# A second layer with an interleaved order of its own: 60 steps of the top-k search, instead of 40, ahead of the delta rule

## What was changed

The number of B hops in the third stage becomes a pair, 40 for the first layer and 60 for the second, and a list of names is woven for each layer. With 60, the second layer's fourth stage has 51 hops of B in place of 71. `advance` takes the layer and uses its list. All four engines that walk the lanes use it; no instruction is added or removed.

```diff
-        B_A = 40
+        B_A = (40, 60)
         G_D = 92
-        order = weave(D=DH) + weave(D=I_HOPS, I=I_HOPS) + weave(D=D_I, A=A_HOPS, B=B_A) + \
-            weave(D=D_HOPS - D_A, G=G_D, B=B_HOPS - B_A) + weave(G=G_HOPS - G_D, T=T_HOPS) + weave(S=S_HOPS)
-
-        def advance(lanes):
+        orders = [weave(D=DH) + weave(D=I_HOPS, I=I_HOPS) + weave(D=D_I, A=A_HOPS, B=b) +
+                  weave(D=D_HOPS - D_A, G=G_D, B=B_HOPS - b) + weave(G=G_HOPS - G_D, T=T_HOPS) + weave(S=S_HOPS) for b in B_A]
+
+        def advance(l, lanes):
 
             lanes = dict(lanes)
-            for name in order:
+            for name in orders[l]:
                 if name in lanes:
                     next(lanes[name])
@@ (in each of SyncE, TensorE, ScalarE and VectorE)
-                advance(lanes)
+                advance(l, lanes)
```

More of the change, by code:

```diff
@@ L1937, in att_act @@
                         yield
-                advance(dict(D=proj_act(), I=index_act(), B=bisect_act(), G=gdn_act(), S=ssd_act(), T=att_act()))
+                advance(l, dict(D=proj_act(), I=index_act(), B=bisect_act(), G=gdn_act(), S=ssd_act(), T=att_act()))
                 def square2(c, n):
```

## The program it belongs to

```python
for l in range(DEPTH):                       # 2 layers
    h = rms_norm(x, norm1_g) * (1 + scale1) + shift1
    u = h @ w_in                             # split into the heads' inputs
    gdn_out = gdn_mixer(...)                 # conv, chunks of 64, triangular solve, state
    score = einsum(relu(qi . ki), wi)        # indexer
    _, sel = lax.top_k(score, 256)           # per query
    att = softmax(q . k[sel]) @ v[sel]
    ssm_out = ssd_mixer(...)
    x = x + gate1 * (concat(gdn_out, att, ssm_out) @ w_out)
    x = x + gate2 * conv_ffn(x)
```

## Where the time went without the edit

| | |
|---|---|
| time, median of 3 | 4184.43 us (4180.91 to 4187.42) |
| profiled execution, its own time | 4182.27 us |
| its span in the trace | 4179.8 us |
| mean granted clock of TensorE, share of full | 0.978 |
| TensorE busy | 3958.8 us (95%) |
| VectorE busy | 2237.8 us (54%) |
| ScalarE busy | 1082.9 us (26%) |

### One profiled run, no edit

One profiled execution on the slowest core, in us unless ns is written; L12 is line 12 of the kernel. 1 busy time (PEld: TensorE's weight loads), 2 busy tenths in 40 slices (PEclk: granted clock), 3 DMA queues, 4 the chain that ended last, 5 costly groups with the idle time before them and its releaser, 6 DMA issues.

```text
span 4179.8 us, 54686 instructions
## 1 busy us (share of the span) xinstructions
PE 3958.8 (95%) x21234; PEld 2221.1 (53%) x21264; DVE 2237.8 (54%) x4580; ACT 1082.9 (26%) x2250; POOL 66.7 (2%) x124
## 2 busy tenths in 40 slices
PE   6999998889999999999999999979899999999997
PEld 3545554567555555545555455546675555555553
DVE  3256667546355444554542576674463554445446
ACT  2246553334210000000022465524341100000001
POOL 0000000000000000000000000000000000000000
PEclk9999999999999999999999999989999999999998
DMA  6234111323322231120132121122323111101111
GB/s 226 75 129 141 46 57 44 114 90 126 106 76 91 95 118 61 41 86 31 42 119 82 50 78 50 59 80 106 112 74 121 36 41 41 41 31 67 60 36 61
DMA packets 128066, 327.94 MB, mean 78 GB/s; under 512 B 10816, under 2 KB 61696, under 8 KB 121280
## 3 DMA queue, kind: packets, MB, share of 16 engines
q1 hardware_dynamic: 107968, 268.79, 18.5%
q0 software_dynamic: 9792, 35.86, 2.2%
q10 hardware_dynamic: 10048, 19.80, 1.6%
HBM read 261.42 MB, written 54.47 MB: 76 GB/s over the span
## 4 chain that ended last, share of the span: by engine, by line
PE 80%; DVE 11%; DVEq 3%; ACT 2%; issue 2%; ACTq 1%; DMA 0%; SPq 0%
PE PS L1407 36%; PE PS L867 11%; PE PS L1151 5%; PE PS L1430 4%; DVE big L2048 3%; PE PS L852 2%; DVE big L2051 2%; DVE big L2227 2%; PE PS L976 2%; PE PS L1318 2%; PE PS L1500 1%; DVE hT L2051 1%; PE PS L801 1%; PE PS L1338 1%; PE PS L905 1%
## 5 line engine op out<-in xcount | busy, mean ns | idle before, releaser
L867 PE MATMUL PS<-hT,ring 128*128 128x512 f32 (+1 forms) x2304 | 831.9, 505 | 2.7 <-ACTq L1726 2.7
L867 PEld LDWEIGHTS PS<-hT,ring 128*128 128x128 f32 x2304 | 366.5, 193 | 319.2 <-issue 302.8
L1407 PE MATMUL PS<-hT,ring 128*128 128x512 f32 x832 | 367.5, 593 | 5.6 <-issue 5.6
L1407 PE MATMUL PS<-xT 128*128 128x512 f32 x704 | 309.9, 592 | 3.4 <-DVEq L2804 2.7
L1407 PE MATMUL PS<-hT,xT 128*128 128x512 f32 x704 | 310.8, 594 | 0.0
L1407 PEld LDWEIGHTS PS<-hT,ring 128*128 128x128 f32 x832 | 157.1, 190 | 205.1 <-issue 204.9
L1760 ACT ACTIVATE big<-xT,tk 128x896 bf16<-128x896 f32 (+2 forms) x192 | 231.7, 1207 | 55.4 <-DVEq L2244 43.7
L2227 DVE TENSOR_SCALAR_CACHE_REDUCE big<-xT,tk 128x384 bf16<-128x384 f32 (+5 forms) x262 | 215.1, 821 | 25.8 <-issue 0.5
L1151 PE MATMUL PS<-big,ring 128*128 128x512 f32 x512 | 227.0, 592 | 0.0
L1407 PEld LDWEIGHTS PS<-xT 128*128 128x128 f32 x704 | 133.5, 190 | 172.8 <-issue 167.7
L1571 ACT ACTIVATE big<-big 128x1152 f32<-128x1152 f32 x72 | 83.8, 1163 | 543.5 <-DVEq L2987 529.6
(11 more groups left out here) (393 smaller groups left out, 5307.5 us busy)
## 6 DMA issues: line engine op xcount, KB each, us to landing
big<-in_w_ada SPq DMA_DIRECT2D x80, 512.0 KB, 6.1
ring<-in_w_in SPq DMA_DIRECT2D x54, 512.0 KB, 3.6
scr<-big POOLq DMA_DIRECT2D x40, 576.0 KB, 3.1
ring<-in_w_gate SPq DMA_DIRECT2D x44, 512.0 KB, 3.6
ring<-in_w_up SPq DMA_DIRECT2D x44, 512.0 KB, 4.5
ring<-in_w_out SPq DMA_DIRECT2D x32, 512.0 KB, 3.5
hT<-in_kcache SPq DMA_DIRECT2D x16, 1024.0 KB, 6.5
hT<-in_vcache SPq DMA_DIRECT2D x16, 1024.0 KB, 7.0
```

What stands on the lines that cost most here:

```text
L867: x = mm(PS[:, o:o + m], w[:, k, :], hT[:, k, c0:c0 + m], start=(k == 0), stop=(k == KT - 1))
L1407: i = mm(bank(b), w[:, k, :], x[:, k, :], start=(k == 0), stop=(k == n - 1))
```

## On the chip

Run time went up by 0.75%.

The changed kernel takes 4216.85 us against 4185.93 us of before in the same comparison: a ratio of 1.0075 (95% interval 1.006 to 1.0089), 31 us slower. The forecast was 4195 us, 4175 to 4215: right in direction, too small in size, and the time lies just above the range. Each of the two medians is over four executions of which one fell into a much slower state (8195.78 us before, 6997.02 us after); the ratio is taken from the three others, whose medians are 4184.43 and 4216.05 us.

What follows compares the result with a forecast made beforehand. The prediction took VectorE's work in program order to pace the fuller stretch, with TensorE unable to run ahead. A 28 us loss there minus 17 us gained later made +11 us: 4195 us, range 4175 to 4215.

Steps and rivals of the forecast that it cites:

- The cost of the fuller stretch: Second layer's projection tiles beside the search: 6.7 more rounds lose about 28 us, 18 us early and 10 us later.
- the forecast added 5.3 us: First ten rounds, over 3.4 tiles of that stretch: a whole extra round, 5.3 us a tile, 18 us.
- it had 20.8: Later rounds there cost about 4.6 us, so a tile becomes 20.8 us: 10 us over 3.4 tiles.
- VectorE's work in the program's order as the pace: Same stretch: lane order leaves VectorE's gaps unusable; of 17.94 us, two rounds take 10.7, the tile's work and waits 7.2.
- TensorE can't run ahead: Same stretch: ScalarE empties TensorE's banks in the same order as it counts; no separate size given.
- the gain in the later stretch: Delta rule's stretch, losing 6.7 rounds, with masks over more hops: 17 us of waits and lower clock go.
- the waits that it counted: TensorE's three longest waits for VectorE in the delta rule's stretch: 11.0, 7.0 and 5.6 us, 23.6 us together.

## Afterwards

### Why the forecast had the direction and missed the size

The kernel became 31 us slower because 6.7 rounds of the top-k search were moved into a stretch of the second layer that had no room for them: the stretch grew from 109.1 to 139.4 us, 30.3 us, and the later stretch that was relieved gave nothing back in sum. This later stretch is the delta rule's, told here in four pieces from the first matmul of one of its token groups to that of the next: together 455.9 us before and 456.6 us after.

- **The cost of the fuller stretch was forecast at 28 us and measured at 30.3 us.** Right in size. Among the first ten rounds, a projection tile and its rounds took 23.7 us in place of 17.94, where the forecast added 5.3 us; behind them 21.8 us, where it had 20.8. (For these later tiles it set the full 17.94 us against the 20.8, although about half of them already held shorter rounds before; by its own terms an estimate of the sum is then about 31 us.) With 50 steps instead of 60 the stretch took 120.9 us, so the first ten steps that are added cost 11.8 us.
- **The reason given for it was half right, and so the nearness of the size is in part luck.** The forecast took VectorE's work in the program's order as the pace. With 22.6 us of VectorE's counting left out in this stretch it became only 7.5 us shorter, and with 21.2 us of ScalarE's counting left out instead, 7.6 us. VectorE was busy for 107.49 and ScalarE for 99.89 of 139.4 us. A round ends when both have counted; VectorE then settles the bit and makes the next candidate, and only then does ScalarE go on. The projection tile's convolution taps stand on VectorE in one round of the three, and ScalarE's evacuations and activations of the tile are spread over all three, so each round lasts as long as its slower engine (5.4, 6.4 and 10.0 us in a late period), and the sum of the slower ones is more than either engine's work. The rows of the period and the two runs bear this out; no run moved the taps or the evacuations to another round. The chain of waits, which is followed back from the end of the stretch, agrees. Before, by line, with its longest piece (start us, us, what):

```profile
by line: PE PS L867 26.6%; DVE big L2048 14.1%; ACT big L1760 12.0%; DVE big L2227 11.9%; issue 7.4%; ACTq L1766 5.8%; ACT big L1571 3.2%; DVEq L2377 1.9%; ACTq L1726 1.3%; DVE tk L2250 1.3%; DVE tk L2231 1.3%; DVE tk L2237 1.3%; DVE tk L22
...
2426.81 26.42 PE PS L867 x84
```

and after:

```profile
by line: ACT big L1760 33.3%; DVE big L2048 13.8%; DVE big L2227 11.7%; issue 8.1%; ACTq L1763 3.9%; ACT big L1571 2.9%; ACTq L1726 2.9%; ACT big L1723 2.6%; ACTq L1766 2.0%; DVE tk L2250 2.0%; DVE tk L2231 2.0%; DVE tk L2048 1.9%; DVE tk L
```

  Before, the projection's matmuls (L867) had 26.6%, nearly all of it in the one piece that ends the stretch; ahead of 2426.81 us the chain already ran through VectorE and ScalarE, which fits with the cost of the first ten steps. After, it runs through these two to the end, and ScalarE's counts (L1760) rose from 12.0% to 33.3%.
- **TensorE can't run ahead, because ScalarE empties its banks in the order in which it counts: right.** It waited for ScalarE's evacuation of its banks (18.8 us in four waits, of 22.2 us in all). With 24 matmuls more put ahead of those waits the stretch took 138.6 us, no longer than without them.
- **The step that failed is the gain in the later stretch: "I estimate that 17 us of waits and of lower clock go."** Measured: +0.7 us instead of -17. The last of the four pieces did become 9.6 us shorter, at a clock of 0.95 in place of 0.90, but the first became 8.9 us longer and the two between 1.4. There are two parts to it.

  First, the waits that it counted were for the most part not made by the work that left. With seven rounds left out of the later stretch and the earlier one untouched, the four pieces took 449.8 us, 6.1 us less than before, and the kernel 4180.49 us against 4183.86. TensorE is nearly full in the first two pieces, where most of the rounds stood (over 90 of 96 us). Its longest wait in the later stretch stands at the end of the search, where VectorE settles the last bit, makes the thresholds and counts once more without a break in its program. TensorE's timeline before has this wait (the number in brackets, and who ended it):

```profile
2732.99 1.11 PE L1088 MATMUL PS<-big 64*64 64x64 f32 x8 [8.84 <-DVE big L2048]
```

  VectorE's timeline before shows the block, from its first instruction over the last of its counts to the one that TensorE waits for:

```profile
2720.96 0.16 DVE L2051 TENSOR_TENSOR tk<-tk 128x7 int32<-128x7 f32 x1
...
2727.18 1.30 DVE L2227 TENSOR_SCALAR_CACHE_REDUCE big<-xT,tk 128x1040 bf16<-128x1040 f32 x1
...
2732.08 0.85 DVE L2048 SCALAR_TENSOR_TENSOR big<-PS,ga,big 64x64 f32<-64x64 f32 x4
```

  The change only moves this block, and with the seven rounds left out TensorE's longest wait in the four pieces was still the one behind this block, 6.8 us. TensorE's timeline after has the wait again, with another waiter:

```profile
2750.97 1.12 PE L1081 MATMUL PS<-xT 64*64 64x64 f32 x16 [6.30 <-DVEq L2483]
```

  VectorE's timeline after has the same block ahead of it, down to the operation that TensorE waits for:

```profile
2738.66 0.17 DVE L2051 TENSOR_TENSOR tk<-tk 128x7 int32<-128x7 f32 x1
...
2745.30 1.30 DVE L2227 TENSOR_SCALAR_CACHE_REDUCE big<-xT,tk 128x1040 bf16<-128x1040 f32 x1
...
2750.20 0.69 DVE L2051 TENSOR_TENSOR big<-big,PS 128x512 f32<-128x512 f32 x1
```

  Second, even the 6 us didn't come: TensorE's waits in the fuller stretch bring its clock down, and the next piece starts at the lower one. The granted clock was 1.00 in that stretch before and 0.90 after, a mix of the two levels, 1.2 and 2.4 GHz. In the piece behind it, the first of the four, the same matmuls kept TensorE busy for 97.02 us instead of 90.94. Over seven traces this piece took 94.7 and 96.2 us at a mean clock of 1.00, 100.5 at 0.98, 101.4 twice at 0.97, 102.0 at 0.95 and 105.1 at 0.94. With TensorE given 24 matmuls of no use ahead of its waits in the fuller stretch, the clock there held at 0.98, the first piece took 100.5 us, and the four pieces took 451.4 us, most of the way from 456.6 to 449.8.

  The Trainium skill, "TensorE: Matmul & The Clock Gate", Part 1, says that the chip sets this clock by how busy TensorE has lately been; the trace agrees, with 0.90 where TensorE waited for 22 of 139 us and 0.98 where all but 8.0 us of these waits were filled.
- **The range** ended at 4215 us because the sum took the 17 us off; without them the same terms give 4184 + 28 = 4212 us, 5 us from the measured time.

The first piece grew by 8.9 us over before, and the filled waits returned 4.6 us. Of the 4.3 us between, 1.8 us is TensorE busy for longer (92.78 against 90.94 us) and 2.5 us is TensorE idle for longer (7.7 against 5.3 us). What stays open is whether that idle time comes of VectorE and ScalarE entering the piece late, and why the last piece runs at a higher clock than before.

### What to carry to other kernels

When two engines hand a loop back and forth, price a fuller interleave (more rounds of the loop to each tile of other work) by the slower engine of each round, with the other work that the program order puts into that round, not by either engine's busy share. Before crediting a relieved stage, ask for each of its waits whether the work that made it is the work that leaves: a block that only moves takes its wait along. Ask also whether TensorE was already full there. And a stage in which TensorE now waits hands a lower clock to the stage behind it, so a gain there can vanish without any new wait.

### What the runs showed of the hardware

In the fuller stretch TensorE had five waits of 3.2 to 5.7 us, 22.2 us of 139.4 in all, and its mean granted clock was 0.90; in the stretch before, with waits of 2.7 us of 109.1, it was 1.00. In the 20 us behind the fuller stretch, of which TensorE was idle for 6, the clock was 0.79:

```profile
2485.00:2505.00 20.00, 13.94 (x73) 7.44 (x72) 7.53 (x22) 11.86 (x22) 0.53 (x1) 0.79 0.30 102
2505.00:2525.00 20.00, 19.96 (x212) 12.38 (x212) 9.88 (x22) 8.03 (x14) 0.00 (x0) 0.86 0.13 38
```

In the next 20 us it was still 0.86, with TensorE busy throughout. Matmuls with no use, in a bank that nobody read, cost nothing in this stretch, which other engines pace (138.6 us with them, 139.4 without), and left the kernel at 4207.25 us, a ratio of 1.0059 to before in place of 1.0075.
